# Delta rule of a hybrid backbone: the strength beta moved into the decay exponent, key scalings on VectorE, the third group of tiles one slot later than the second

**Trace summary.** How to read it: one execution, slowest core, us unless ns; L and a number is a source line. 1 busy time by engine, 2 the same in 40 slices (tenths; PEclk the granted TensorE clock), 3 DMA queues, 4 the chain that set the end, 5 groups by cost and what they waited for, 6 DMA issues and landing times.

```text
span 2216.7 us, 29883 instructions
## 1 busy us (share of the span) xinstructions
PE 1916.5 (86%) x11988; PEld 1234.3 (56%) x11988; DVE 932.7 (42%) x1869; ACT 748.0 (34%) x1615; POOL 411.7 (19%) x467
## 2 busy tenths in 40 slices
PE   4987998897999988997969988978977888879898
PEld 2654443353555543774646544467476476577486
DVE  1677554012333364334655411562552551542542
ACT  2552444301222224213524531333432532433421
POOL 0002676600000000000004420024033042051000
PEclk8997999998999999998979999978978988989999
DMA  8010000111000233342020021010200100102132
GB/s 307 29 67 12 1 1 1 60 58 57 1 1 0 79 124 132 124 142 99 20 69 1 1 97 61 25 30 4 53 3 14 51 3 26 39 3 87 55 109 91
DMA packets 61579, 118.43 MB, mean 53 GB/s; under 512 B 5192, under 2 KB 28012, under 8 KB 61313
## 3 DMA queue, kind: packets, MB, share of 16 engines
q1 hardware_dynamic: 40321, 57.60, 8.1%
q0 software_dynamic: 8640, 33.75, 4.4%
q10 hardware_dynamic: 12480, 25.17, 3.1%
HBM read 96.47 MB, written 19.96 MB: 53 GB/s over the span
## 4 chain that ended last, share of the span: by engine, by line
PE 61%; issue 10%; POOL 6%; DVE 6%; PEld 4%; DMA 4%; ACT 4%; DVEq 2%; POOLq 1%; PEldq 1%; ACTq 0%; SPq 0%
PE ps L532 9%; PE ps L1038 6%; PE ps L1095 6%; PEld ps L1853 4%; PE ps L1422 3%; PE ps L1447 3%; PE ps L904 3%; PE ps L1262 3%; PE ps L1264 3%; PE ps L1263 3%; PE ps L866 2%; PE ps L889 2%; DVE work L935 2%; POOL work L840 2%; PE ps L890 1%
## 5 line engine op out<-in xcount | busy, mean ns | idle before, releaser
L840 POOL TENSOR_TENSOR work<-gg,work 128x512 f32<-128x512 f32 (+3 forms) x208 | 227.3, 1114 | 212.7 <-ACT gg L1003 171.5
L935 DVE TENSOR_REDUCE work<-ps 128x1 f32<-128x512 f32 (+2 forms) x272 | 145.1, 562 | 124.0 <-PE ps L866 122.4
L1853 PE MATMUL ps<-hT,wring 128*128 128x512 f32 (+1 forms) x576 | 189.7, 492 | 8.0 <-SPq L2226 5.6
L532 PE MATMUL ps<-wring,hT 128*128 128x512 f32 (+2 forms) x576 | 193.7, 495 | 0.0
L1003 ACT ACTIVATE gg<-ps 128x512 f32<-128x512 f32 (+3 forms) x256 | 128.7, 517 | 147.1 <-PE ps L890 84.9
L532 PEld LDWEIGHTS ps<-wring,hT 128*128 128x128 f32 x576 | 109.4, 193 | 79.0 <-issue 70.8
L1853 PEld LDWEIGHTS ps<-hT,wring 128*128 128x128 f32 x576 | 95.6, 192 | 103.4 <-issue 99.4
L2316 POOL DMA_DIRECT2D wring<-in_w_in_odd x17 | 16.2, 960 | 661.2 <-PEq L1855 220.3
L1038 PE MATMUL ps<-hT,wring 128*128 128x512 f32 (+1 forms) x384 | 130.3, 502 | 4.3 <-DVEq L184 4.3
L866 PE MATMUL ps<-kA,qA 128*128 128x128 f32 (+3 forms) x336 | 114.1, 374 | 18.1 <-DVE window_r L923 5.9
L1095 PE MATMUL ps<-wring,hT 128*128 128x512 f32 x288 | 125.8, 599 | 4.4 <-SPq L1641 2.5
(11 more groups left out here) (299 smaller groups left out, 3501.2 us busy)
## 6 DMA issues: line engine op xcount, KB each, us to landing
work<-in_w_mod ACTq DMA_DIRECT2D x10, 2048.0 KB, 13.2
work<-in_x_sample SPq DMA_DIRECT2D x16, 512.0 KB, 6.5
...
```

The costliest lines, as they stand in the source:

```text
L532: mm = pe.matmul(ps[:, 2 * (t % 2) + b, 0:n], hT[:, k, t * P:(t + 1) * P], w[:, k, :], start=(k == 0), stop=(k == KD - 1))
L840: mm = pool.tensor_tensor(to, pT[2 * (i % 2) + j][:, 0:(qb - qa) * P], to, ALU.add)
L935: v.tensor_reduce(dst, src, AX.X, ALU.max).then_inc(sm("mx_used"), 1)
L1853: mm = pe.matmul(ps[:, PROJ_BANK[n], 0:m], w[:, k, b * P:(b + 1) * P], hT[:, k, o:o + m], start=(k == 0), stop=(k == KD - 1))
```

**Timings so far.**

| | us |
|---|---|
| median of 3 runs | 2218.61 (2210.66 to 2219.35) |
| profiled execution | 2218.53 |
| its span, first to last instruction | 2216.7 |
| PE busy | 1916.5 (86% of the span) |
| DVE, ACT, POOL busy | 932.7, 748.0, 411.7 |
| mean granted clock of PE | 0.924 of full speed |

**Computes.**

```python
gc = jnp.cumsum(chunk(g), axis=-1)
decay = jnp.exp(jnp.where(incl, gc[..., :, None] - gc[..., None, :], -jnp.inf))
kb = kc * bc[..., None]                                   # bc: the strength, beta = sigmoid(b)
t_mat = jnp.where(strict, jnp.einsum('bnhid,bnhjd->bnhij', kb, kc) * decay, 0.0)
rhs = jnp.concatenate([vc * bc[..., None], kb * jnp.exp(gc)[..., None]], axis=-1)
sol = lax.linalg.triangular_solve(jnp.eye(CHUNK) + t_mat, rhs, left_side=True, lower=True)
u, w = sol[..., :dv], sol[..., dv:]
att = jnp.einsum('bnhid,bnhjd->bnhij', qc, kc) * decay
q_dec = qc * jnp.exp(gc)[..., None]
k_dec = kc * jnp.exp(g_last[..., None] - gc)[..., None]
# scan over the chunks:
v_new = u_n - w_n @ s;  o_n = qd_n @ s + att_n @ v_new;  s = s * exp(gl_n) + kd_n.T @ v_new
```

**Patch.**

- The logarithm of beta goes into the exponent of the decay: `c_gb` = gc - ln(beta), where ScalarE computes ln(1 + exp(-b)), once per layer, and two small instructions of VectorE add it to gc. `d_A` then holds decay times beta (beta of the key's token), so that K K' needs one multiplication, and K Q' times `d_A` holds beta as well. The factor beta of `v_new` in the scan goes, and `c_er`, which scales `d_K`, is multiplied by beta once per layer instead.
- The set-up of a group is now 4 instructions of VectorE rather than 18: two multiplications of 64x384 in step `t`, after which POOL is told at once, and two of 64x192 in a step of its own, `c`, for which only PE's `first` waits. All three groups' `t` and `c` stand ahead of the slots; `a` of the first group follows, those of the others stand behind slots 0 and 1.
- The scalings of the keys leave POOL. `d_K` is a step `d` of VectorE behind slots 4, 5 and 6, and `s_kb` follows VectorE's own addition after the last `y`.
- `LATER` is (0, 1, 2): the third group starts one slot behind the second, and the list is one slot shorter.

```diff
--- before.py
+++ after.py
@@ -1719,7 +1719,7 @@
         N72 = 2 * NT * 4
         er_ = Region(NT * QW)
         c_w = er_.take(60)
-        c_g, c_gc, c_beta, c_eg, c_er, c_nb, c_dec = (er_.take(N72) for _ in range(7))
+        c_g, c_gc, c_beta, c_gb, c_eg, c_er, c_nb, c_dec = (er_.take(N72) for _ in range(8))
         er3 = Region(er_.at)
         d_qT, d_kT = er_.take(T), er_.take(T)
         d_k = er_.take(T).rearrange("p (t n) -> p t n", n=P)
@@ -1799,6 +1799,8 @@
 
         def ab_sums_act(act):
             act.wait_ge(sm("ab_pe"), 2)
+            z16 = c_z.rearrange("p (t n) -> p t n", n=16)
+            act.activation(z16[:, :, 0:8], z16[:, :, 8:16], ACT.Ln)
             act.activation(c_gc, ps[:, 4, 0:N72], ACT.Copy)
             act.activation(c_eg, ps[:, 4, 0:N72], ACT.Exp)
             act.activation(c_er, ps[:, 5, 0:N72], ACT.Exp)
@@ -1829,6 +1831,12 @@
             v.drain()
             v.wait_ge(sm("ab_act"), 2)
             v.tensor_scalar(c_nb, c_eg, -1.0, None, ALU.mult)
+            v.tensor_tensor(c_er, c_er, c_beta, ALU.mult)
+            z16 = c_z.rearrange("p (t n) -> p t n", n=16)
+            tih = lambda ap: ap.rearrange("p (t h) -> p t h", h=4)
+            for i in range(2):
+                v.scalar_tensor_tensor(tih(c_gb[:, 36 * i:36 * i + 36]), z16[:, :, 4 * i:4 * i + 4], BIG,
+                                       tih(c_gc[:, 36 * i:36 * i + 36]), ALU.min, ALU.add)
 
 
         TOK = [(0, 512, 2), (512, 512, 514), (T_S, T_P, T_S + 4)]
@@ -1962,7 +1970,7 @@
             for g in range(NG):
                 for i, a in UNITS6:
                     t = NG * g + a
-                    mm = v.scalar_tensor_tensor(d_A[:, i, t, :], d_Q[:, i, t, :], col(c_gc, i, t, h), cst("causal", i, P), ALU.subtract, ALU.min)
+                    mm = v.scalar_tensor_tensor(d_A[:, i, t, :], d_Q[:, i, t, :], col(c_gb, i, t, h), cst("causal", i, P), ALU.subtract, ALU.min)
                 mm.then_inc(sm("s_D"), 1)
             for b in range(2):
                 convolve(b)
@@ -1998,17 +2006,18 @@
             return ap[:, u * CH:(u + 1) * CH]
 
         STAGES_OF_GROUP = ["first"] + [x for k in range(1, NLEV) for x in (f"y{k}", f"zx{k}")] + ["cross1", "cross2", "w"]
-        LATER = (0, 1, 3)
-
-        BESIDE = {0: [], 1: [("t", 2, 0), ("a", 1, 0)], 2: [("t", 2, 1)], 3: [("a", 2, 0)], 7: [("q", 0, 0)], 9: [("q", 1, 0)], 11: [("q", 2, 0)]}
+        LATER = (0, 1, 2)
+
+        BESIDE = {0: [("a", 1, 0)], 1: [("a", 2, 0)], 4: [("d", 0, 0)], 5: [("d", 1, 0)], 6: [("d", 2, 0)],
+                  7: [("q", 0, 0)], 9: [("q", 1, 0)], 11: [("q", 2, 0)]}
 
         def sys_steps():
 
             for g in range(NG):
                 yield "g", g, 0
-            for g in range(2):
+            for g in range(NG):
                 yield "t", g, 0
-                yield "t", g, 1
+                yield "c", g, 0
             yield "a", 0, 0
             for slot in range(len(STAGES_OF_GROUP) + LATER[-1]):
                 for g in range(NG):
@@ -2032,8 +2041,8 @@
         XPS_AT = places("first", "zx")
         XL_AT = {g: n for (g, k), n in X_AT.items() if k == LAST + 1}
         TK_AT = {x: n + 1 for n, x in enumerate(x for what, g, k in sys_steps() for x in (
-            [(g, 0), (g, 1)] if what == "t" and k == 1 else [(g, k + 1)] if what == "y" and k < LAST else []))}
-        SETUP_AT = {x: n + 1 for n, x in enumerate((what, g) for what, g, k in sys_steps() if what == "a" or (what == "t" and k == 1))}
+            [(g, 0), (g, 1)] if what == "t" else [(g, k + 1)] if what == "y" and k < LAST else []))}
+        SETUP_AT = {x: n + 1 for n, x in enumerate((what, g) for what, g, k in sys_steps() if what in ("t", "c", "a"))}
         NTK, NSETUP = len(TK_AT), len(SETUP_AT)
         NY, NX_ = NG * LAST, NG * NLEV
 
@@ -2056,6 +2065,7 @@
                     mm.then_inc(sm("s_G_ps"), 1)
                 elif what == "first":
                     pe.wait_ge(sm("s_Tk"), NTK * h + TK_AT[g, 0])
+                    pe.wait_ge(sm("s_setup"), NSETUP * h + SETUP_AT["c", g])
                     for u in range(6):
                         for rows in HALVES:
                             mm = pe.matmul(ublock(ps[rows, y_bank(g), :], u), ublock(s_Z[g][rows], u), cst("ident_c")[rows], start=True, stop=True)
@@ -2147,22 +2157,24 @@
                 N = NG * h + g
                 t0 = NG * g
                 tiles = slice(t0, t0 + 3)
+                kk = ps[:, y_bank(g), 0:3 * P].rearrange("p (a n) -> p a n", n=P)
                 if what == "t":
-                    if k == 0:
-                        v.wait_ge(sm("s_G_ps"), N + 1)
-                        v.wait_ge(sm("s_E"), N + 1)
-                    for u, (i, a) in enumerate(UNITS6):
-                        if i != k:
-                            continue
-                        t = t0 + a
-                        for half in HALVES:
-                            v.scalar_tensor_tensor(ublock(s_T[g][half], u), ps[half, y_bank(g), a * P + half.start:a * P + half.stop], col(c_beta, i, t, h)[half],
-                                                   d_A[half, i, t, half], ALU.mult, ALU.mult)
+                    v.wait_ge(sm("s_G_ps"), N + 1)
+                    v.wait_ge(sm("s_E"), N + 1)
+                    for half in HALVES:
+                        mm = v.tensor_tensor(units(s_T[g])[half], kk[half, :, half].unsqueeze(1).to_broadcast([CH, 2, 3, CH]),
+                                             d_A[half, :, tiles, half], ALU.mult)
+                    mm.then_inc(sm("s_setup"), 1)
+                elif what == "c":
+                    for i in range(2):
                         own, other = HALVES[i], HALVES[1 - i]
-                        v.scalar_tensor_tensor(ublock(s_cross[g][own], a), ps[own, y_bank(g), a * P + other.start:a * P + other.stop], col(c_beta, i, t, h)[own],
-                                               d_A[own, i, t, other], ALU.mult, ALU.mult)
-                    if k == 1:
-                        v.drain().then_inc(sm("s_setup"), 1)
+                        v.tensor_tensor(s_cross[g][own, :].rearrange("p (a n) -> p a n", n=CH), kk[own, :, other],
+                                        d_A[own, i, tiles, other], ALU.mult)
+                    v.drain().then_inc(sm("s_setup"), 1)
+                elif what == "d":
+                    for i, a in UNITS6:
+                        mm = v.tensor_scalar(d_K[:, i, t0 + a, :], d_k[:, t0 + a, :], col(c_er, i, t0 + a, h), None, ALU.mult)
+                    mm.then_inc(sm("s_K"), 1)
                 elif what == "a":
                     kq = ps[:, z_bank(g), 0:3 * P].rearrange("p (a n) -> p a n", n=P)
                     for i in range(2):
@@ -2176,13 +2188,15 @@
                     v.wait_ge(sm("s_Y_ps"), NY * h + Y_AT[g, k])
                     v.tensor_tensor(units(s_R[g]), units(ps[:, y_bank(g), 0:GC]), cst("ident_c").unsqueeze(1).unsqueeze(1).to_broadcast([P, 2, 3, CH]),
                                     ALU.add).then_inc(sm("s_R"), 1)
+                    if k == LAST:
+                        for u, (i, a) in enumerate(UNITS6):
+                            mm = v.tensor_scalar(s_kb[g][:, u * P:(u + 1) * P], d_k[:, t0 + a, :], col(c_nb, i, t0 + a, h), None, ALU.mult)
+                        mm.then_inc(sm("s_kb"), 1)
             phase_end(v)
 
         def sys_pool(pool, h):
             for what, g, k in sys_steps():
-                N = NG * h + g
-                t0 = NG * g
-                if what == "t" and k == 1:
+                if what == "t":
                     pool.wait_ge(sm("s_setup"), NSETUP * h + SETUP_AT["t", g])
                     lv = cst("level0").rearrange("p (i n) -> p i n", i=2).unsqueeze(2).to_broadcast([P, 2, 3, CH])
                     pool.tensor_tensor(units(s_Z[g]), units(s_T[g]), lv, ALU.mult)
@@ -2192,15 +2206,6 @@
                 elif what == "y" and k < LAST:
                     pool.wait_ge(sm("s_Y_ps"), NY * h + Y_AT[g, k])
                     k = k + 1
-                elif what == "y":
-                    pool.wait_ge(sm("s_Y_ps"), NY * h + Y_AT[g, LAST])
-                    for u, (i, a) in enumerate(UNITS6):
-                        mm = pool.tensor_scalar(s_kb[g][:, u * P:(u + 1) * P], d_k[:, t0 + a, :], col(c_nb, i, t0 + a, h), None, ALU.mult)
-                    mm.then_inc(sm("s_kb"), 1)
-                    for i, a in UNITS6:
-                        mm = pool.tensor_scalar(d_K[:, i, t0 + a, :], d_k[:, t0 + a, :], col(c_er, i, t0 + a, h), None, ALU.mult)
-                    mm.then_inc(sm("s_K"), 1)
-                    continue
                 else:
                     continue
                 lv = cst(f"level{k}").rearrange("p (i n) -> p i n", i=2).unsqueeze(2).to_broadcast([P, 2, 3, CH])
@@ -2253,11 +2258,10 @@
         def scan_act(act, h):
             for n in range(NST):
                 for i in range(2):
-                    t, _, _ = step_of(i, n)
                     act.wait_ge(sm("d_vn_ps"), 2 * (NST * h + n) + 1 + i)
```

(2 more changed lines are left out.)

**Effect.** Change in run time: -3.6%.

| | before | after |
|---|---|---|
| median, us | 2216.78 (4 runs, 2210.66 to 2219.35) | 2136.78 (4 runs, 2134.18 to 2141.44) |
| ratio, 95% interval | | 0.9638 [0.9617, 0.9658] |
| span of the profiled execution, us | 2216.7 | 2132.4 |
| mean granted clock | 0.924 | 0.943 |

The change saves 80 us. The forecast was 2151; the time lies in its wide range (2130 to 2172), outside its own range (2141 to 2161), and at the figure of the first rival (2136). Measured again beside the experiments, the same kernel had a median of 2138.64, ratio 0.9649 [0.9635, 0.9664].

A forecast was written before the change was run, and what follows sets the result against it. PE, busy 86% of the span, was taken as the bound, losing time to waits and low clock. 2218.5 - 66.8 (four solves) - 2.4 (scan) + 1.5 (gates) = 2150.8, said as 2151 us; own range 2141 to 2161, 8 in 10 2130 to 2172.

The forecast's parts named there:

- the first rival: In front and tail of the solves PE's clock stays up: 3.7 us less per head, 2136 us; chance 0.17.
- The front: Solve's start: PE waits 0.12, 0.65, 0.35 before first `first`, first `y`, second group's `first`; 1.8 for VectorE's addition; 2.9 us.
- The middle: Solve from group 0's second `y` to its `cross1`: 35.5 blocks at 0.70 us, 24.85 us, scalings hidden on VectorE.
- The rival in which VectorE becomes the bound: Solve's middle: scalings at POOL's 0.66 us each make VectorE slower than PE; 9 us per head, 2187 us; chance 0.05.
- The tail: Solve from group 0's `cross1` to the scan: 12.9 us at high clock, with a wait for ScalarE before the second `w`.
- The clock: Low PE clock left per solve: 2.5 us in the front and 1.2 for the last `w`; bounds 0 and 8.8.
- every wait over 2 us: Argument against the clock staying up: in the kernel before, each such PE wait is followed by low-clock blocks.
- the copy: Scan: ScalarE's copy without a column as scale takes 0.272 instead of 0.367 us; 0.6 us per head, 2.4 in all.
- The gates: Gates: the logarithm adds one table load, 1.28 us, and 0.2 for itself, while PE waits for ScalarE; 1.5 us added.
- the drain: Gates: the skill page's drain behind a table switch would add 1.4 us; not counted, as the trace showed none.

The follow-up runs named there:

- e2_scal: Kernel before the change with only the key scalings moved from POOL to VectorE, order and set-up as before: 2178.32 us, ratio 0.9819.
- e11_setup: Changed kernel with the scalings back on POOL and LATER = (0, 1, 3), so only the new set-up is left: 2180.64 us, ratio 0.9837.
- e9_later3: Changed kernel with only LATER set back to (0, 1, 3), the third group two slots behind again: 2146.75 us, ratio 0.9678.
- e8_col: Changed kernel with the scan's copies scaled by a column of ones again: 2138.9 us, ratio 0.9646.
- e0_after: The changed kernel itself, unaltered, measured again as the reference beside the experiments: 2138.64 us, ratio 0.9649.
- e3_undo: Changed kernel with only the key scalings put back on POOL: 2164.29 us, ratio 0.9759.
- e7_table: Changed kernel with one joint table load for exp and log ahead of the logarithm, in place of two: 2137.22 us, ratio 0.9638.
- e5_fill: Kernel before the change, all waits kept, with 33 unread 128x256 matmuls per head put ahead of PE's waits: 2190.21 us, ratio 0.9872.
- e4_small: Changed kernel with the set-up's wide instructions split into 12 (step t) and 6 (step c) of 64x64 per group: 2153.33 us, ratio 0.9700.
- e1_later: Kernel before the change with only the third group's place changed, LATER = (0, 1, 2): 2191.0 us, ratio 0.9868.

**Why the prediction was right, and where its sizes were off.**

The order of causes held: solves first, by far; scan and gates small. The waits were taken away where the forecast said. What it had too large is the low clock that it left in the change. The parts that were mis-sized are 9.2 us in the solves (76.0 against 66.8) and 4.7 outside (7.1 against 2.4), together 13.9 of the 14.2 by which the forecast was too high.

- **The front.** Forecast 0.12 + 0.65 + 0.35 + 1.8 = 2.9 us of waits; measured 0.56 + 0.65 + 0.17 + 1.41 = 2.8, with the cause of each as said. The 0.44 too little in the first: POOL took 1.50 us from its first to its second instruction there, 1.26 in the earlier trace rows, and the Gram matrices ended at 6.11, not at 6.33. In the last two heads nearly the same sum is made of 0.65 and 2.13, and of 0.65 and 2.04.
- **The middle.** No wait, blocks 0.70 apart. `cross1` of the first group starts 39.27 us after the first Gram matrix (1491.42 - 1452.15), forecast 39.3. The scalings were taken at 0.27 each and 1.6 a batch; they are 0.28 and start 0.20 apart, 1.50 and 1.26 a batch. The rival in which VectorE becomes the bound needed 0.47.
- **The tail.** 13.3 us (1504.71 - 1491.42), forecast 12.9, with other waits: 0.32 and 0.84 for ScalarE and 0.98 for the barrier, where I had 0.13 before the last `zx`, 1.05 before the second `w` and 0.75 before the last. The first `w` starts 4.5 us after `cross1`, not 4.0. Without any low clock the forecast had 52.2; the two first solves took 52.56 and 52.74, and in the first the 0.4 are the tail's.
- **The clock** is the term that was mis-sized. I took 3.7 us per solve, by the waits of over 2 us in the earlier trace rows. The front's longest wait is 1.41 and 1.65 us in two heads, and behind it nothing is low: the term is 0 there. In the others it is 2.13 and 2.04, low blocks follow, and the solve takes 54.48 and 54.41, 1.8 above the other two. The last `w` of all four is at the high level (1.60), where I allowed 1.2. So the term is 0.9 on average, not 3.7; with the tail's 0.4 against it, that is about the 9.2 us. The prediction held against a high clock that every wait over 2 us is followed by low blocks, and itself forecast none over 1.8 (two heads have one). Taken at its word this speaks for the rival, which deserved more than 0.17; but that the total came out at its 2136 is partly luck: it had no low clock in any solve, which would be 5.4 us less than the four solves took, and the layer outside them gave 4.7 us more than it had.
- **The length of a wait does not tell the fall.** Before, a fourth fall stands in the tail, behind waits of 0.53 and 0.75 us, which the prediction's "every wait over 2 us" leaves out. With these same waits the last `w` is high in all four solves of e2_scal and of e11_setup and in two of e9_later3, and low in the other two. The wait for the addition is followed by low blocks once at 1.83 us, and not at 1.82 and 1.83 in two other heads of the same execution (e8_col). In the 28 solves that have the change's set-up (after, e0_after, e3_undo, e7_table, e8_col, e9_later3, e11_setup) the fall comes in eleven, with waits of 1.83 to 2.13; the waits of the other 17 are 1.40 to 1.83. In these eleven the low level with which the solve begins lasts 4.8 to 5.2 us into it, in the others 3.7 to 4.5. The two go together, and no run separates them. What sets the fall stays open.
- **The clock reaches further than the solve.** The scan now starts at the high level in all four heads. I had no term for it. e5_fill separates it: 1.6 us per scan from the clock, and e8_col gives the 0.56 of the copy, for which I had 0.6; together 2.2, the measured 2.19. Four scans of that are 8.6, of which one slower pre stage, 1.6, is taken off again.
- **VectorE's and POOL's busy time.** VectorE is 27.8 us in a solve, as forecast (28). POOL is 17.9, not 23, a slip: of its 57 instructions 36 scalings go, and 21 at 0.86 are left. Nothing in the sum hung on it.
- **The gates.** Forecast 1.5, measured 1.57. The next activation starts 1.30 us after the load began (1366.21, 1367.51), which leaves no room for the drain that I had set against it. By the Trainium skill, page "ScalarE: Activation LUTs", section "What ACT_TABLE_LOAD costs", a switch takes about 2.66 us with its drain; the trace does not show that here.

How the three parts share the gain was not in the forecast. Alone they give 9.4 (scalings), 8.9 (set-up) and 6.5 us (distance) per solve, 24.8 together, where all three give 19.0 (the after profile) or 18.7 (e0_after). Taken away again the scalings cost 4.1 and the distance 0.7. The set-up was not taken away whole: e4_small gives back only the number of its instructions, for 3.4. So scalings and distance overlap: they cover the same hole, which shows as 7.35 us with neither (e11_setup), 1.39 and 2.78 with the distance alone (e1_later), under 1 with the scalings alone (e2_scal). The clock's share is counted in each of them too. Whether the set-up overlaps with the other two was not measured. Why the wait is 1.41 us in one solve and 2.04 in another, the rows tell. In the fourth solve the Gram matrices stay at the low level longer (granted clock 0.60 against 0.69 in their windows), so VectorE's addition starts 11.25 instead of 11.03 us after the first of them (1882.18 - 1870.93, 1463.18 - 1452.15). POOL's factor came sooner there, and PE had its first `first` started without a wait: it is done 0.41 earlier with what stands before the addition (9.81 us after the first Gram matrix, not 10.22). 0.22 + 0.41 is the difference, 0.63. Open stays why POOL took 1.09 us from L2202 to L2204 in the one and 1.50 in the other.
